# Constant products without a reader in two waits of TensorE between value sums and output products

**Profiler page.** How to read it: one execution, slowest core, us unless ns; L and a number is a source line. 1 busy time by engine, 2 the same in 40 slices (tenths; PEclk the granted TensorE clock), 3 DMA queues, 4 the chain that set the end, 5 groups by cost and what they waited for, 6 DMA issues and landing times.

```text
span 1749.9 us, 25351 instructions
## 1 busy us (share of the span) xinstructions
PE 1581.6 (90%) x10238; PEld 1108.2 (63%) x10238; DVE 745.2 (43%) x1482; ACT 384.2 (22%) x843; POOL 175.9 (10%) x129
## 2 busy tenths in 40 slices
PE   5999988999999989888889999889999999889885
PEld 4886867775666645545468778668755666546552
DVE  4434566344433323323443554662553333233224
ACT  5232445320000000000242325443100000000012
POOL 2000140010000000000210003201100000000001
PEclk8999989989999999999989999899899999999998
DMA  7991100277999999999933011030699999999995
GB/s 264 200 235 49 49 1 28 117 288 319 420 421 420 420 421 421 421 421 420 356 123 106 31 49 49 1 125 36 283 416 421 420 420 421 421 421 420 420 421 217
DMA packets 97008, 477.34 MB, mean 273 GB/s; under 512 B 12194, under 2 KB 32674, under 8 KB 47744
## 3 DMA queue, kind: packets, MB, share of 16 engines
q1 hardware_dynamic: 86736, 447.13, 62.8%
q0 software_dynamic: 10160, 28.58, 6.2%
HBM read 453.40 MB, written 30.15 MB: 276 GB/s over the span
## 4 chain that ended last, share of the span: by engine, by line
PE 62%; SPq 17%; DMA 7%; DVE 7%; ACT 4%; issue 2%; POOL 0%; POOLq 0%; DVEq 0%; ACTq 0%
PE bank L1117 21%; SPq L598 17%; PE bank L1275 14%; PE bank L1298 7%; PE bank L1263 5%; PE bank L1173 2%; DMA region_qk<-w_down 2%; DMA trn<-w_down 2%; DMA ring<-w_up 2%; DVE ring_r L1529 2%; PE bank L1241 2%; PE bank L1333 1%; PE bank L1216 1%; PE bank L1159 1%; PE bank L1415 1%
## 5 line engine op out<-in xcount | busy, mean ns | idle before, releaser
L1275 PE MATMUL bank<-ring,work 128*64 128x256 f32 x3456 | 394.5, 381 | 34.3 <-DMA ring<-w_up 15.5
L1275 PEld LDWEIGHTS bank<-ring,work 128*64 128x64 f32 x3456 | 244.6, 137 | 175.5 <-issue 31.9
L1117 PE MATMUL bank<-ring_r,trn_r 128*128 128x384 f32 (+3 forms) x768 | 205.1, 351 | 11.1 <-DVE ring_r L1529 5.0
L1896 DVE COPY work<-bank 128x256 f32<-128x256 f32 x64 | 27.2, 425 | 441.3 <-PE bank L1284 441.3
L1117 PE MATMUL bank<-ring_r 128*128 128x512 f32 (+3 forms) x512 | 183.9, 359 | 0.0
L1117 PE MATMUL bank<-trn_r,ring_r 128*128 128x512 f32 x512 | 171.1, 407 | 12.4 <-DVE ring_r L1529 12.4
L1117 PEld LDWEIGHTS bank<-ring_r,trn_r 128*128 128x128 f32 x768 | 138.5, 191 | 23.6 <-issue 9.0
L1529 DVE TENSOR_TENSOR ring_r<-ring,ring_r 128x1024 fp32r<-128x1024 f32 (+3 forms) x64 | 70.0, 1106 | 141.4 <-ACT ring_r L813 141.3
L1263 PE MATMUL bank<-work_r,nat_r 128*128 128x256 f32 x512 | 123.5, 283 | 0.0
L1117 PEld LDWEIGHTS bank<-trn_r,ring_r 128*128 128x128 f32 x512 | 97.5, 190 | 38.3 <-DVE ring_r L1529 15.0
L1882 DVE RECIPROCAL work<-work 128x256 f32<-128x256 f32 x64 | 112.2, 1753 | 2.2
(11 more groups left out here) (215 smaller groups left out, 2040.7 us busy)
## 6 DMA issues: line engine op xcount, KB each, us to landing
ring<-w_up SPq DMA_DIRECT2D x64, 2048.0 KB, 32.7
ring<-w_gate SPq DMA_DIRECT2D x44, 2048.0 KB, 30.9
region_qk<-w_down SPq DMA_DIRECT2D x22, 2048.0 KB, 32.8
ring<-w_down SPq DMA_DIRECT2D x22, 2048.0 KB, 33.0
v_log<-w_gate SPq DMA_DIRECT2D x20, 2048.0 KB, 33.1
trn<-w_down SPq DMA_DIRECT2D x20, 2048.0 KB, 32.9
ybuf<-zeros POOLq DMA_DIRECT2D x2, 4096.0 KB, 29.5
ring<-w_out SPq DMA_DIRECT2D x4, 2048.0 KB, 8.3
```

Source lines behind the costliest of these rows:

```text
L1117: ins = pe.matmul(dst, lhs, rhs, start=start and n == 0, stop=stop and n == 2)
L1275: ins = pe.matmul(dst[half * CAP:(half + 1) * CAP, 0:256], xt[:, k, column:column + CAP], w[:, h, j, half * 256:(half + 1) * 256], start=k ...
L1896: v.tensor_copy(hidt, bank[5][:, 0:256]).then_inc(E.hidt_ready, 1)
```

**Starting point.**

- median of three runs: 1753.39 us (1752.11 to 1755.03)
- profiled execution: 1751.67 us, its span 1749.9 us
- mean granted TensorE clock: 0.963
- TensorE busy: 1581.6 us (90%)
- VectorE busy: 745.2 us (43%)
- ScalarE busy: 384.2 us (22%)
- DMA, mean: 273 GB/s
- chain that ended last: TensorE 62%, DMA issues of SyncE 17%, DMA 7%, VectorE 7%, ScalarE 4%

**Reference program.**

```python
def mixer_block(h, w_in, b_forget, g_ret, g_sb, g_fox, w_out, pos):
    ...
    o_ret = from_heads(o_ret) * jax.nn.silu(gate_r.astype(f32))
    ...
    o_sb, o_fx = causal_block_mixers(to_heads(q_s, N_SB), to_heads(k_s, N_SB), to_heads(v_s, N_SB),
                                     to_heads(q_f, N_FOX), to_heads(k_f, N_FOX), to_heads(v_f, N_FOX), log_f)
    o_sb = from_heads(head_rms_norm(o_sb, g_sb))
    o_fx = from_heads(head_rms_norm(o_fx, g_fox))
    merged = jnp.concatenate([o_ret, o_sb, o_fx], axis=-1).astype(h.dtype)
    return merged @ w_out

def reference(x, ...):
    for l in range(DEPTH):
        mix = mixer_block(rmsnorm(x, norm_mix[l]), ...)
        x = x + mix.astype(x.dtype)
        ffn = hier_moe(rmsnorm(x, norm_ffn[l]), ...)
        x = x + ffn.astype(x.dtype)
    return rmsnorm(x, norm_final)
```

**Modification.** Behind the last value sums of a layer, `all_read` waits until the last reader of bank 1 is done, and 14 constant products are written to that bank, ahead of the transposes of merged tile 0. Behind the transposes of merged tile 1, and ahead of the output product of tile 0, there are eight more.

```diff
                 pe.wait_ge(out_split, (l + 1) * 8)
                 pe.wait_ge(route_loaded, 16 * (l + 1))
+                all_read(l, ("sacc", N_SB - 1, 1))
+                keep_running(1, 14)
                 for kind, t in OUT_ORDER:
                     if kind == "m":
                         pe.wait_ge(merged, l * NT + t + 1)
                         transposes(l, "m", t)
+                        if t == 1:
+                            keep_running(1, 8)
                     elif kind == "g":
                         transposes(l, "g", t, of=x)
                     elif kind == "out":
```

**After the run.** New time over old: 0.9972, so close to no change.

The changed kernel takes 1746.9 us, the median of 20 runs (1741.45 to 1756.28); the kernel before takes 1752.8 us, also the median of 20 runs (1745.63 to 1759.35). The ratio is 0.9972 with an interval of 0.9961 to 0.9983: 4.9 us faster (0.0028 x 1752.8), between 3.0 and 6.8 us.

The account below looks back on a forecast made before the run. The prediction took the kernel to wait on a chain there, not on engine throughput; 2.2 us from transposes plus 1.4 us from output products made 3.6 us, forecasting 1749.8 us, range 1747.2 to 1753.2 us.

Parts of the forecast that it names:

- The clock does it, not the instructions: Behind the last value sums: the change removes nothing; what changes is TensorE's granted clock, 0.50 over the 16 transposes before.
- 2.3 us of them into the 4.2 us wait and 1.3 us into the second one: Added products at full clock: 14 take 2.3 us, eight take 1.3 us, both inside waits and off the path.
- The other side: The 14 fail to hold the clock; eight cost 2.6 us in a 1.9 us gap; about 1754.8 us; slower: chance 0.05.
- 1.1 us per layer from the transposes: Eight transposes on the chain go from 1.96 us at half clock to 0.87 us at full; 2.2 us both layers.
- 1.4 us from the output products, in layer one only: First 48 output products of layer one, started at low clock, took 12.56 us against layer two's 11.20 us: 1.4 us gained.
- sum of 3.6 us: Whole gain: 2.2 us from transposes in both layers plus 1.4 us from layer one's output products.
- The gain passes through: Behind the output products: what follows is chained to their end, so the gain should reach the kernel time.
- a microsecond either way for the clock around routing: Around routing: a shift of this size can move the later fall and rise of the clock by a microsecond either way.

**Why the prediction was right, and where its sum was too small.**

The main cause is the granted clock of TensorE in two short waits. Before, TensorE stood idle for 4.2 us behind the last value sums of a layer, the clock fell from 1.00 to 0.50 (2.4 to 1.2 GHz), and the transposes on the critical chain ran at half speed, in some layers a part of the first output products too. With 14 constant products in that wait and eight in the next one, ahead of the first output product, the clock is 1.00 from the value sums on, and the stretch from the last value sums to the first picked rows takes 84.7 to 84.8 us per layer, where two traces of the kernel before took 86.0 to 87.6 us. Over both layers that is 3.8 to 5.1 us, and the measured gain is 4.9 us (ratio 0.9972, 0.9961 to 0.9983). On the 1753.39 us from which the forecast started, the ratio gives 1748.5 us, inside the forecast's 1747.2 to 1753.2 us and 1.3 us below its middle value of 1749.8 us; the plain median of the 20 runs, 1746.9 us, lies 0.3 us below that range.

- **The clock does it, not the instructions.** The forecast rested on this, and it held. With the same 22 products per layer made 16 columns wide the clock was 0.50 over the transposes as before, the first output tile of layer one took 12.96 us, and the kernel 1752.99 us (ratio 0.9991, 0.9976 to 1.0005), against 1752.86 us of the kernel before beside it. Over whole executions the mean granted clock was 0.963 before, 0.962 with the narrow products and 0.968 with the wide ones (25, 10 and 20 runs). The Trainium skill, "TensorE: Matmul & The Clock Gate", Part 1 (The HAM clock gate), states that the array's clock knows two levels, 1.2 and 2.4 GHz, set by how busy TensorE has been; the traces agree, with 0.50 over transposes behind an idle wait and 1.00 behind a filled one.
- **The products themselves cost nothing.** The forecast put 2.3 us of them into the 4.2 us wait and 1.3 us into the second one. They took 2.44 and 1.46 us, and 1.75 and 1.47 us stayed idle behind them. The other side, in which the clock falls all the same and the eight products delay the output by 0.7 us per layer, did not happen. With the eight alone, where the clock did fall, the delay was 0.2 us in layer one and none in layer two, so that price too was set too high: the clock rose while the eight ran, or ahead of them.
- **1.1 us per layer from the transposes: the size came out partly by luck.** The forecast let the eight transposes on the chain go from 1.96 us to the 0.87 us of a later tile, and the first output product came 1.05 us sooner behind the value sums (9.8 to 8.75 us) in both layers. But the split was another: 0.85 us from the clock (1.96 to 1.11 us), and 0.2 us from a pause ahead of the first transpose, which the forecast did not count and which was 0.25 us before and 0.04 us after (0.04 us with narrow products as well).
- **1.4 us from the output products, in layer one only: this term was too small.** It was read from one trace, in which the first output tile took 12.56 us in layer one and 11.20 us in layer two. A second trace of the same kernel shows 12.88 and 12.81 us, so the term was 1.4 us in one execution and 3.3 us in another. With the products it is 11.2 us each time. The forecast's sum of 3.6 us was thus just below the 3.8 to 5.1 us that the stretch gives back. The measured 4.9 us lies above it too, though its interval of 3.0 to 6.8 us holds both.
- **The two groups need each other.** The forecast priced the eight products only as a possible cost and did not say that the gain in the output products hangs on them. With the 14 alone the clock stayed up over the transposes but fell inside the output product (12.8 us in both layers), and the kernel came to 0.9985 (0.9965 to 1.0004). With the eight alone the transposes stayed slow, ratio 0.9991 (0.9968 to 1.0014). The stretch from value sums to picked rows, summed over both layers, is 173.3 and 174.5 us with none, 172.7 us with the 14 alone and 172.4 us with the eight alone, 169.4 and 169.5 us with both. That each group is needed is shown by where the clock was low; how much each keeps alone rests on one trace, and the times do not separate it from nothing.
- **The gain passes through.** Expected, and seen: from the picked rows of layer one to the first product of layer two 500.6 to 501.2 us pass in seven of eight traces, with and without the products (502.4 us in the other, one of two of the changed kernel). With the change in layer one alone the kernel kept 3.0 us of gain (0.4 to 5.6 us). The forecast left a microsecond either way for the clock around routing, and the part from the end of the first output product to the picked rows did vary from 64.1 to 65.5 us.
- **Not everything between the two profiles is the change.** The two spans differ by 6.5 us, of which 3.9 us lie in the changed stretches. The largest piece of the rest, 3.2 us, comes from where the clock falls in the front of layer two, from its first product to the end of its value sums, ahead of that layer's new products; against it, the experts of layer one took 1.5 us longer in that trace, and 0.8 us came ahead of any changed instruction. That front took 273.6 to 274.2 us in three traces, all with the 14 wide products in layer two, and 276.7 to 277.6 us in the other five. One of the five is the kernel with the change in layer one alone, which had executed the same instructions up to there as the changed kernel. Why the short stretch showed only with products in layer two stays open; a steady 3 us from it would make the gain about 7.5 us, above the interval of 3.0 to 6.8 us.

**What to carry to other kernels.**

Where TensorE waits a few microseconds on a chain of small steps and the products behind it are on the critical chain, read the granted clock of the stretch behind the wait, not the idle time alone: here the wait was paid twice, as 4.2 us of idle time and as 1.96 us in place of 1.11 us for the transposes behind it. Filling it with wide products that nobody reads paid here, where they ended before the wait did. Look also at the next wait: with only the first of two filled, the slow stretch moved from the transposes into the output products, and the trace kept 1.3 us of the 4.5 us that both give on average. What a half-clock stretch costs is to be read from several executions, as its place wanders.

**What the runs showed that was not expected.**

- The clock can fall after the idle time is over. With the 14 products alone TensorE stood idle for 2.77 us at a granted clock of 1.00 throughout, began the output product at full speed, and ran part of it slowly: the clock was 1.00 in its first microsecond and 0.50 two microseconds in, and the 48 products took 12.8 us in place of 11.2 us, in both layers. The kernel before did the same in layer two of one of its two traces, with 1.00 over the first 1.4 us and 0.51 in the microsecond behind them.
- The same kernel meets the fall and the rise of the clock at different places from one execution to the next: 12.56 and 11.20 us, or 12.88 and 12.81 us, for the same two output tiles. Part 1 of the Trainium skill's "TensorE: Matmul & The Clock Gate" states that the number of slow matmuls at the start of one kernel varies from run to run. The figures just given show a variation of this kind behind waits inside a kernel. The 20 runs of the kernel before spread over 13.7 us.
- A first transpose behind an empty wait of 4.2 us starts 0.25 us after its data, behind a wait with products in it 0.04 us, whether they are wide or narrow and whether the clock is up or falling. Those kernels also wait for the last reader of the bank ahead of the products. What makes the 0.2 us was not tried.
